# A top-256 selection cut into two phases, its second phase on half-width rows, with three gate groups kept ahead of the selected lists on TensorE

## What was changed

VectorE takes only the 128 best of each partition at full width. It then compares the 128th best of the two partitions of a row: the partition whose entry is better (`won`) may hold more of the row's 256 best, the other holds none beyond its 128. The scores left of the better partition are spread over both partitions of the row, one half each (1028 wide), and another 16 rounds take the 128 best of each half. At the end the two halves of the second phase are joined by an elementwise choice and sorted by seven stages of compare and exchange, and the result is merged with the worse partition's 128. The last replace of all is left out. The lists are cut into five chunks instead of four, and GpSimd maps them at other taps; the first is mapped during the convolution and not ahead of it. The prompt's indexer projections `kiP`, `kw`, `qiP` move behind the first `b` and `a` groups on TensorE, with their weights loaded a second time. `FRONT` stays 3: three pairs of gate products stay ahead of `offs`.

```diff
@@ -135,6 +135,7 @@
 PCONV = 2
 GATES = [[("gcP", g, c), ("gcS", g, c)] for g in range(4) for c in range(2)]
 BY_VECTOR = 8
+FRONT = 3
 MICRO = ("T", "KQ", "QK", "EX", "PT", "PV", "OS", "croot", "lroot")
 
 
@@ -166,7 +167,7 @@
 
 def branch_jobs():
 
-    jobs = [job for gate in GATES[3:] for job in gate] + [("cv", 0), ("croot", 0)]
+    jobs = [job for gate in GATES[FRONT:] for job in gate] + [("cv", 0), ("croot", 0)]
     for t in range(NT):
         jobs += ([("cv", t + 1)] if t + 1 < NT else []) + [("cn", t)] + ([("croot", t + 1)] if t + 1 < NT else [])
     jobs += [(kind, g, c) for g in range(4) for c in range(2) for kind in ("cbP", "cbS")]
@@ -389,14 +390,14 @@
     jobs += [("scn",)] + turned(1, 0) + [("scnew",)] + turned(1, *range(1, KXP))
     jobs += [("sc", i, c, b) for c in range(4) for b in range(4) for i in range(2)]
     jobs += [("hT", t, s) for t in range(PT) for s in range(2)]
-    jobs += [("kiP",)] + [("kw", t) for t in range(PT)]
-    for g in range(2):
-        jobs += [("qiP", g, c) for c in range(2)]
     jobs += [("state", s) for s in range(2)]
     for g in range(2):
         for kind in "ba":
             for c in range(2):
                 jobs += [(kind + "P", g, c), (kind + "S", g, c)]
+        if not g:
+            jobs += [("kiP",)] + [("kw", t) for t in range(PT)]
+            jobs += [("qiP", i, c) for i in range(2) for c in range(2)]
     for kind in "kq":
         for g in range(2):
             for c in range(2):
@@ -405,7 +406,7 @@
     for g in range(2):
         jobs += [("v", g, t) for t in range(PT)]
     jobs += [("vS", 0)]
-    jobs += [job for gate in GATES[:3] for job in gate]
+    jobs += [job for gate in GATES[:FRONT] for job in gate]
     jobs += [("offs",)]
     jobs += ATTENTION
     jobs += [("pT", t) for t in range(NT)]
@@ -454,7 +455,8 @@
         TAKEN_AT[_j] = len(TAKEN_AT) + 1
 
 LN_ORDER = [PT] + list(range(PT))
-WGROUPS = ([(C_KI, 72, ("kw", PT), ("kw", PT - 1)), (C_QI, GW, ("qiS", 0), ("qiP", 0, 1)), (C_QI + GW, GW, ("qiT", 0), ("qiP", 1, 1))]
+WGROUPS = ([(C_KI, 72, ("kw", PT), ("kw", PT)), (C_QI, GW, ("qiS", 0), ("qiS", 0)), (C_QI + GW, GW, ("qiT", 0), ("qiS", 0))]
+           + [(C_KI, 72, ("kiP",), ("kw", PT - 1))] + [(C_QI + g * GW, GW, ("qiP", g, 0), ("qiP", g, 1)) for g in range(2)]
            + [(at + g * GW, GW, (kind + "P", g, 0), (kind + "S", g, 1))
               for kind, at, n in (("b", C_B, 2), ("a", C_A, 2), ("k", C_K, 2), ("q", C_Q, 2), ("gc", C_GC, 4), ("ga", C_GA, 4)) for g in range(n)]
            + [(C_V + g * GW, GW, ("v", g, 0), ("vS", 0)) for g in range(2)]
@@ -469,7 +471,7 @@
 GROUP_OF = {}
 for _n, _g in enumerate(WGROUPS):
     _kind = _g[2][0]
-    GROUP_OF[{"kw": ("ki",), "qiT": ("qi", 1)}.get(_kind, (_kind.rstrip("PS"),) + _g[2][1:2])] = _n
+    GROUP_OF[{"kw": ("kiS",), "qiS": ("qiS", 0), "qiT": ("qiS", 1)}.get(_kind, (_kind.rstrip("PS"),) + _g[2][1:2])] = _n
 
 
 WKINDS = ("qiP", "kiP", "kw", "bP", "bS", "aP", "aS", "kP", "kS", "qP", "qS", "v", "gcP", "gcS", "gaP", "gaS",
@@ -480,14 +482,16 @@
 
     kind = job[0]
     if kind in ("kiP", "kw"):
-        return GROUP_OF[("ki",)]
+        return GROUP_OF[("kiS",) if job == ("kw", PT) else ("ki",)]
     if kind in ("abP", "abS"):
         return GROUP_OF[("ab", job[1] // 2 * 2 if kind == "abP" else 2 * job[1])]
     return GROUP_OF[(kind.rstrip("PS"), job[1])]
 
 
-CHUNKS = [(0, 80), (80, 160), (160, 224), (224, TOPS)]
-MAP_AT = {1: 21, 2: 46}
+CHUNKS = [(0, 80), (80, 128), (128, 192), (192, 232), (232, TOPS)]
+MAP_AT = {0: 11, 1: 27, 2: 44, 3: 50}
+FIRST = TOPS // 2
+SPLIT = HALF // 2
 CLEN = PRE + NP + NB * (PRE + NQ) - PRE
 PRODUCTS = {}
 _beside = RINGED[NUM[("bP", 1, 0)]:NUM[("offs",)]]
@@ -1029,10 +1033,9 @@
                         nc.gpsimd.tensor_tensor(convo[:, c, 0:NP], a[:, 0:NP], p[:, 0:NP], ALU.add).then_inc(conv_add, 1)
             for c in range(PCONV):
                 gated(c)
-            physical_rows(0)
             for c in range(PCONV):
                 conv(c)
-            physical_rows(3)
+            physical_rows(len(CHUNKS) - 1)
             for c in range(PCONV, CC):
                 gated(c)
             pl.wait_ge(conv_ready, PCONV)
...
@@ -1952,43 +1955,125 @@
             V = nc.vector
             page, key, row = L[0], L[1], L[2]
             step(V.tensor_copy(ptf, pti))
-            for r in range(TOPS // 8):
-                m = vals[:, r * 8:r * 8 + 8]
-                step(V.max(m, work))
-                V.max_index(idxu[:, r * 8:r * 8 + 8], m, work)
-                step(V.match_replace(work, m, work, TAKEN))
-                for c0, c1 in CHUNKS:
-                    if c1 == r * 8 + 8:
-                        sub = idxu[:, c0:c1]
-                        V.tensor_scalar(L[5].bitcast(U32)[:, c0:c1], sub, 63, None, ALU.bitwise_and)
-                        step(V.tensor_scalar(L[4].bitcast(U32)[:, c0:c1], sub, 6, None, ALU.logical_shift_right))
-                        step(V.tensor_copy(page[:, c0:c1], L[4].bitcast(U32)[:, c0:c1]))
-                        n = CHUNKS.index((c0, c1))
-                        if n:
-                            dve.wait_ge(row_ready, n)
-                        V.tensor_tensor(view(hot_at, (PAGES, c1 - c0)), page[:, c0:c1].unsqueeze(1).to_broadcast([P, PAGES, c1 - c0]),
-                                        C["pagecol"].unsqueeze(2).to_broadcast([P, PAGES, c1 - c0]), ALU.is_equal).then_inc(page_ready, 1)
-                        V.tensor_scalar(key[:, c0:c1], sub, 2.0, C["par"], ALU.mult, ALU.add)
-                        step(V.tensor_scalar(L[6][:, c0:c1], L[5].bitcast(U32)[:, c0:c1], 2.0, C["par"], ALU.mult, ALU.add))
-            v0, k0, reven = vals[0:NS], key[0:NS], row[0:NS]
-            v1, k1, rodd = L[4][0:NS], L[5][0:NS], L[6][0:NS]
-            V.tensor_copy(v1, vals[NS:P, ::-1])
-            step(V.tensor_copy(k1, key[NS:P, ::-1]))
-            c0, c1 = L[3][0:NS], L[7][0:NS]
-            V.tensor_tensor(c0, v0, v1, ALU.is_equal)
-            step(V.tensor_tensor(c1, k0, k1, ALU.is_lt))
-            step(V.tensor_tensor(c0, c0, c1, ALU.mult))
-            step(V.tensor_tensor(c1, v0, v1, ALU.is_gt))
-            step(V.tensor_tensor(c0, c0, c1, ALU.add))
+
+            def page_lists(n, inside, beyond):
+                c0, c1 = CHUNKS[n]
+                sub = idxu[:, c0:c1]
+                V.tensor_scalar(L[5].bitcast(U32)[:, c0:c1], sub, 63, None, ALU.bitwise_and)
+                step(V.tensor_scalar(L[4].bitcast(U32)[:, c0:c1], sub, 6, None, ALU.logical_shift_right))
+                if beyond is None:
+                    step(V.tensor_copy(page[:, c0:c1], L[4].bitcast(U32)[:, c0:c1]))
+                    V.tensor_scalar(key[:, c0:c1], sub, 2.0, inside, ALU.mult, ALU.add)
+                else:
+                    step(V.tensor_scalar(page[:, c0:c1], L[4].bitcast(U32)[:, c0:c1], 1.0, beyond[0], ALU.mult, ALU.add))
+                    V.tensor_scalar(key[:, c0:c1], sub, 2.0, beyond[1], ALU.mult, ALU.add)
+                if n:
+                    dve.wait_ge(row_ready, n)
+                V.tensor_tensor(view(hot_at, (PAGES, c1 - c0)), page[:, c0:c1].unsqueeze(1).to_broadcast([P, PAGES, c1 - c0]),
+                                C["pagecol"].unsqueeze(2).to_broadcast([P, PAGES, c1 - c0]), ALU.is_equal).then_inc(page_ready, 1)
+                step(V.tensor_scalar(L[6][:, c0:c1], L[5].bitcast(U32)[:, c0:c1], 2.0, inside, ALU.mult, ALU.add))
+
+            def rounds(src, r0, r1, inside, beyond=None):
+                for r in range(r0, r1):
+                    m = vals[:, r * 8:r * 8 + 8]
+                    step(V.max(m, src))
+                    ins = V.max_index(idxu[:, r * 8:r * 8 + 8], m, src)
+                    if r + 1 < TOPS // 8:
+                        ins = V.match_replace(src, m, src, TAKEN)
+                    step(ins)
+                    for n, (c0, c1) in enumerate(CHUNKS):
+                        if c1 == r * 8 + 8:
+                            page_lists(n, inside, beyond)
+
+            rounds(work, 0, FIRST // 8, C["par"])
+
+            won, lost, mine, other, parity, at_page, at_key, vb, kb, tie = [sm[:, i:i + 1] for i in range(10)]
+            lo, hi = slice(0, NS), slice(NS, P)
+            V.tensor_copy(vb[lo], vals[hi, FIRST - 1:FIRST])
+            step(V.tensor_copy(kb[lo], key[hi, FIRST - 1:FIRST]))
+            V.tensor_tensor(tie[lo], vals[lo, FIRST - 1:FIRST], vb[lo], ALU.is_equal)
+            V.tensor_tensor(won[lo], vals[lo, FIRST - 1:FIRST], vb[lo], ALU.is_gt)
+            step(V.tensor_tensor(kb[lo], key[lo, FIRST - 1:FIRST], kb[lo], ALU.is_lt))
+            step(V.tensor_tensor(tie[lo], tie[lo], kb[lo], ALU.mult))
+            step(V.tensor_tensor(won[lo], won[lo], tie[lo], ALU.add))
+            step(V.tensor_copy(won[hi], won[lo]))
+            step(V.tensor_scalar(lost, won, -1.0, 1.0, ALU.mult, ALU.add))
+            V.tensor_copy(mine[lo], won[lo])
+            V.tensor_copy(mine[hi], lost[hi])
```

(85 more changed lines are left out.)

## The program it belongs to

```python
def select_keys(scores, q_pos, topk):
    key_pos = jnp.arange(scores.shape[-1])
    admissible = key_pos[None, None, :] <= q_pos[None, :, None]
    masked = jnp.where(admissible, scores, -jnp.inf)
    _, idx = lax.top_k(masked, topk)
    valid = idx <= q_pos[None, :, None]
    return idx, valid
...
    a_glu, b_glu, q, k, v, qi, ki, wi, g_c, g_a = jnp.split(h @ w_in, IN_SPLITS, axis=-1)
    glu = a_glu * jax.nn.sigmoid(b_glu)
    buf = jnp.concatenate([conv_prefix.astype(glu.dtype), glu], axis=1)
    c = jax.nn.silu(layer_norm(causal_depthwise_conv(buf, conv_w, conv_b), lnc_g, lnc_b))
...
    # sample rows
    phys = jnp.take_along_axis(page_table, (pidx // page).reshape(B, -1), axis=1).reshape(pidx.shape)
    kg = jnp.where(sel, cache_k[layer, phys, off], gather_rows(k_new, nidx))
    vg = jnp.where(sel, cache_v[layer, phys, off], gather_rows(v_new, nidx))
    return attend_selected(q, kg, vg, valid)
```

## Baseline

| | |
|---|---|
| median of three runs | 1368.22 us (1366.92 to 1371.75) |
| the profiled execution's own time | 1371.31 us |
| its span in the trace | 1369.5 us |
| busy: TensorE, VectorE, GpSimd, ScalarE | 1213.4, 766.4, 571.5, 411.6 us |
| the chain that ended last, by engine | PE 47%, DVE 27%, DMA 11%, POOL 7%, issue 4%, ACT 3% |

### Profiler output for the unedited kernel

How to read it: one execution, slowest core, us unless ns; L and a number is a source line. 1 busy time by engine, 2 the same in 40 slices (tenths; PEclk the granted TensorE clock), 3 DMA queues, 4 the chain that set the end, 5 groups by cost and what they waited for, 6 DMA issues and landing times.

```text
span 1369.5 us, 18796 instructions
## 1 busy us (share of the span) xinstructions
PE 1213.4 (89%) x7242; PEld 746.6 (55%) x7242; DVE 766.4 (56%) x1414; ACT 411.6 (30%) x852; POOL 571.5 (42%) x518
## 2 busy tenths in 40 slices
PE   3799999989498876878999899999898989999986
PEld 2525677777345443335666468877654544554532
DVE  1529999999987987797644134352522212222216
ACT  2550134355255466663221212231111111111110
POOL 3100077878776665657766000000133443443420
PEclk9999999999799987879999999998999999999998
DMA  9501211123266565657987430372099999999935
GB/s 321 191 27 35 92 62 62 62 85 112 79 199 185 146 198 169 205 179 250 304 292 264 146 97 31 101 311 81 27 371 422 391 417 365 366 417 418 404 132 203
DMA packets 92839, 281.46 MB, mean 206 GB/s; under 512 B 17959, under 2 KB 50551, under 8 KB 81799
## 3 DMA queue, kind: packets, MB, share of 16 engines
q1 hardware_dynamic: 54672, 165.64, 32.0%
q0 software_dynamic: 35520, 111.22, 24.2%
q10 hardware_dynamic: 2559, 3.40, 0.8%
HBM read 300.94 MB, written 23.11 MB: 237 GB/s over the span
## 4 chain that ended last, share of the span: by engine, by line
PE 47%; DVE 27%; DMA 11%; POOL 7%; issue 4%; ACT 3%; SPq 1%; POOLq 0%; DVEq 0%; ACTq 0%
PE ps L1514 9%; POOL arena L1045 6%; DVE arena L1958 6%; DVE arena L1957 5%; PE ps L1538 5%; DVE arena L1959 5%; PE ps L1145 5%; PE ps L1139 5%; PE ps L1358 4%; DMA arena<-scr_x,arena 3%; PE ps L1350 3%; DMA arena<-in_w_dn,arena 2%; PE ps L1227 2%; PE ps L1496 2%; DMA arena<-in_cache_kv,arena 2%
## 5 line engine op out<-in xcount | busy, mean ns | idle before, releaser
L1045 POOL DMA_INDIRECT arena<-in_cache_kv,arena x256 | 265.8, 1038 | 127.2 <-issue 74.1
L1139 PE MATMUL ps<-arena 128*128 128x288 f32 (+2 forms) x1120 | 295.5, 425 | 1.1 <-ACT arena L1689 1.1
L1139 PEld LDWEIGHTS ps<-arena 128*128 128x128 f32 (+1 forms) x1120 | 209.5, 189 | 84.7 <-issue 29.2
L1514 PE MATMUL ps<-arena 128*64 128x256 f32 x1568 | 191.9, 388 | 5.2 <-DMA arena<-in_w_gu 2.9
L1514 PEld LDWEIGHTS ps<-arena 128*64 128x64 f32 x1568 | 110.2, 139 | 84.1 <-issue 29.4
L1095 POOL DMA_INDIRECT scr_ypair<-arena x49 | 50.6, 1032 | 184.4 <-ACT arena L1891 166.6
L1088 POOL DMA_INDIRECT arena<-scr_x,arena x49 | 49.8, 1016 | 182.9 <-DVE arena L2345 168.2
L1612 ACT ACTIVATE arena<-ps 128x256 f32<-128x256 f32 (+5 forms) x138 | 57.9, 430 | 202.8 <-PE ps L1350 64.2
L1024 POOL TENSOR_TENSOR arena<-arena 128x816 f32<-128x816 f32 x58 | 103.1, 1777 | 18.8 <-ACT arena L1630 12.2
L1145 PE MATMUL ps<-arena 128*128 128x256 f32 (+4 forms) x544 | 108.3, 363 | 1.3 <-ACT arena L1748 0.7
L1538 PE MATMUL ps<-arena 128*64 128x512 f32 x392 | 99.2, 629 | 9.2 <-DMA arena<-in_w_dn,arena 9.2
(11 more groups left out here) (350 smaller groups left out, 1707.3 us busy)
## 6 DMA issues: line engine op xcount, KB each, us to landing
arena<-in_w_gu SPq DMA_DIRECT2D x32, 2048.0 KB, 12.0
arena<-in_w_dn SPq DMA_DIRECT2D x32, 1024.0 KB, 14.8
arena<-in_w_in SPq DMA_DIRECT2D x20, 1024.0 KB, 5.4
arena<-scr_q SPq DMA_DIRECT2D x32, 256.0 KB, 4.8
arena<-in_cache_kv,arena POOLq DMA_INDIRECT x256, 4.0
arena<-in_w_o SPq DMA_DIRECT2D x4, 1024.0 KB, 5.3
arena<-in_w_pg SPq DMA_DIRECT2D x4, 1024.0 KB, 9.3
arena<-scr_ypair SPq DMA_DIRECT2D x4, 1024.0 KB, 8.0
```

Source lines behind the costliest of these rows:

```text
L1045: pl.indirect_dma_start(unit_rows[:, 2 * j + t, half * H * HD:(half + 1) * H * HD], None, I["cache_kv"].rearrange("n (h d) -> (n h) d", h= ...
L1139: mm = nc.tensor.matmul(out, w[:, k], hT[:, k, a:b], start=(k == 0), stop=(k == KC - 1))
L1514: mm = nc.tensor.matmul(PS[2 + p % 2][64 * half:64 * half + 64, 0:2 * P], xT[:, p % 3, j, 64 * h:64 * h + 64], w[:, k, half, :], start=(k ...
```

## Timing with the edit

Change in run time: +1.7%.

| | before | after |
|---|---|---|
| median | 1368.21 us | 1391.38 us |
| lowest to highest | 1360.33 to 1372.65 us | 1382.98 to 1394.04 us |
| ratio, 95% interval | | 1.0169 [1.0142, 1.0196] |
| the profiled execution's own time, its span | 1371.31, 1369.5 us | 1389.6, 1387.4 us |

The changed kernel is slower by 23.2 us. The page after says first where to look: VectorE had 27% of the chain that ended last, and now has 9%; GpSimd had 7% and has 14%, with the convolution's adds (L1028) and the maps (L1011) in it. (A q behind an engine's name marks its sequencer, `issue` is time in which an engine waited for nothing that the profile shows.)

What follows compares the result with a forecast made beforehand. The prediction took the merged list to bound the kernel, with GpSimd's last map deciding when it is ready: about 383 us instead of 358. All that follows moves with it, 1368 + 24 = 1392 us, range 1378 to 1402.

Steps and rivals of the forecast that it cites:

- That the list bounds the kernel: TensorE finishes the third gate pair at 340.0 us and idles 18.27 us until VectorE's merge releases `offs`; attention starts behind it.
- What the rounds save: On VectorE, 16 rounds of three passes at half width save about 52 us.
- That the new selection alone would end the list about 20 us sooner: VectorE's savings less its added work end the list about 20 us sooner; TensorE could use at most 18.27 us.
- What stands behind the last map: GpSimd's last map ends at about 357 us (353.5 before), with about 26 us of VectorE work behind it (5 before).
- That all that follows moves with the list: List at about 383 us instead of 358; later work on TensorE, VectorE and GpSimd moves with it, 24 us.
- That GpSimd decides, by the end of its last map: GpSimd's paced convolution and maps end at about 357 us and, with the sort behind, set the list at about 383 us.
- The sum that fails: VectorE's added work: some 8 us between the phases, 20 us for the sort and some 5 us around it.
- The strongest way to the other side: GpSimd finishes convolution and maps by about 315 us, list ready when TensorE arrives, about 1351 us; faster by over 0.3%: 0.09.

## Looking back

### Why the prediction was right, and where its reason was too narrow

The main cause: the merged list, for which TensorE and all of attention wait, came 22.5 us later (380.8 instead of 358.3 us), and the time rose by 23.2 us, to 1391.4 against a forecast of 1392. Half-width rounds saved 52 us of VectorE's time, but everything that was added lies one behind the other ahead of the list and beside a busy GpSimd, both by waiting for its maps and by operations that it slows.

**That the list bounds the kernel: right.** TensorE was through with the gates at 339.3 us (340.0 before), and waited 41.5 us instead of 18.3 for the list.

**What the rounds save: right.** Forecast 52 us, measured 52.4: the last 16 rounds took 59.5 us instead of 111.9 (1232 ns a pass against 2299), with the very last replace left out.

**That the new selection alone would end the list about 20 us sooner: borne out.** With GpSimd's adds cut to 8 columns, the products ahead of the gates and the last map earlier, the list came at 338 us, some 20 us sooner than before and 15 us ahead of the old selection under the same treatment of its adds and products (353.3). Of the 338, 4.7 us are a wait for the tap at which that run puts the last map.

**What stands behind the last map: right, and shown.** Forecast were 357 us for the end of the map and 26 us of VectorE behind it; measured are 355.8 and 24.8 (before: 353.5 and 4.7). Of the 24.8 the sort is 17.3, forecast 20; with the sort alone left out the kernel took 1373.6 us instead of 1391.4. This is the plainest account of the loss: 20 us more behind the map, and a map 2.3 us later.

**That all that follows moves with the list: only roughly.** In the two profiled executions the experts' stage starts 15.8 us later (1003.6 instead of 987.9 us) and the end comes 17.9 us later, where the medians lie 23.2 apart: between the list and the experts the changed kernel took 622.9 us and the one before 629.6. Why is open, and so it is partly luck that 1391.4 lies so close to 1392.

**That GpSimd decides, by the end of its last map: too narrow.** VectorE was not standing idle there with its saved time in hand; it came to that wait at 350.6 us, only 5.3 us early. With that map ended 15.3 us sooner and nothing else changed, the list gained 2.9 us. The sum that fails is VectorE's own, which added 8 us between the phases and 25 for the sort and around it. From the end of the first 16 rounds (214.5 us; 214.0 before) to that wait VectorE needed 136.0 us, and the old selection 140.3 to its own: nearly all of the 52 us was spent again. The stretch between the phases took 18.2 us (231.3 to 249.5). The merge ahead of the wait took 14.0 instead of 4.5. Preparing the chunks for their maps, for which the sum had no term, took 44.2 us instead of 23.9: four chunks instead of three, and 6.1 us of waits for maps.

With GpSimd's adds made small, the products earlier and the last map moved, the three took 7.2, 3.4 and 23.3 us, and the whole 93.4. Only 3.3 of the 42.6 us between 136.0 and 93.4 are waits for maps; the rest is operations that last longer beside GpSimd's load, 29 of them by more than half a microsecond. The rounds themselves do not: 2299 and 1232 ns a pass in both kernels.

The Trainium skill, page "SBUF — State Buffer", section "Who interferes with whom", states that VectorE shares its second pair of ports to SBUF with GpSimd as an exclusive lock: copies and scalar operations can contend for it, in the modes that use both ports, operations with two inputs contend with a GpSimd instruction that reads SBUF, and an operation with at most one input outside those modes does not. The traces agree: a copy of 64x128 took 1.95 us beside GpSimd's adds and 0.22 without them, an operation on two inputs of 64x256 took 1.87 and 0.42, and the one-input passes of the selection take the same in either case.

**Why neither half shows alone.** With small adds and the order kept, the list came at 371.2 us, because VectorE then waited 25.1 and 17.6 us for maps that stand behind paced products. With the map moved and the adds kept it came at 377.9. With the products spread only up to the first gate, which brings both VectorE and GpSimd forward, it came at 371.2 and the time at 1381.0 us, 10 us less than the changed kernel. Only with adds, pace and map treated together did it come at 338; two of the three at a time were not tried. So the pace of GpSimd's work and the operations that it slows are two limits that lie close together: with either one eased alone the list still came at 371 us or later.

**The strongest way to the other side**, GpSimd through by about 315 us and a time of 1351, would have been a faster kernel: where its last map ended at 312.6 us, TensorE waited 1.35 us, and the experts' stage began 28.5 us sooner than in the kernel before. Only 19.8 of those are the list's; between the list and the experts the kernels run here took from 621 to 630 us, which was not followed further. That run leaves the sums of two channels out, took 1335.4 us and has an experts' stage of 370.8 us; with the 381.6 us of the kernel before it would be some 1346 us, an estimate. A kernel that does all the work and gets there was not shown.

Open also remains what the moved projections and their second load cost (a few us at most, and not resolved: without the sort the changed kernel took 6.0 us more than the kernel before, with runs 8.7 us apart), and what keeping the three gate pairs ahead of the list costs; an order with the gates behind it was not tried.

### What to carry to other kernels

Where a saving on one engine is followed by a hand-over to another and back, ask what now stands behind the last hand-over: a short sort there costs its full length, while rounds saved ahead of it may only turn into waiting. Price added VectorE operations by rows taken beside the same GpSimd load, not by rows from a quiet stretch: here fifteen short ones cost 1.4 to 2.0 us each instead of 0.15 to 0.5. Count the preparation for each hand-over too: here VectorE spent 44.2 us on preparing four chunks, and 23.9 on three before. And where two limits lie close together, test them together, since each alone looks harmless.

### What was not expected of the hardware

A VectorE operation that meets GpSimd's stream can be held for about as long as one GpSimd instruction, whatever its own size: a comparison of 64x1 elements took 1.88 us (0.15 without the load) beside adds of 1.6 to 1.9 us, and a cast of 128x48 took 4.33 us beside a map operation of 4.50 us. Not each one is: of the fifteen operations on one element per partition between the phases three took longer, 0.75, 1.46 and 1.88 us. GpSimd loses too: its adds took 1903 ns in the mean after the change, against 1777 before; none of the 58 before took over 1.94 us, and nine after took 2.04 to 3.49, each beside such operations of VectorE. The passes of the selection (MAX8, FIND_INDEX8, MATCH_REPLACE8) meet none of it, at 2.28 to 2.30 us for 2052 elements in every kernel.
